# Late token rows of a hybrid attention and state-space layer: squares in mid step, normalising and differences behind the step's last read, row stores and reloads in the next step

## Chip, cores and metric

One core of one Trainium2 chip. The metric is the device time of one execution in microseconds. Three runs of the kernel before took 2194.19, 2194.35 and 2195.32 us; their median, 2194.35, is the time that is compared.

## What is computed

One decoder layer on 2048 tokens of 1024 features, in float32. The part that matters here comes first:

```
u    = rms_norm(x, norm_pre_w)                # per token: x * rsqrt(mean(x*x) + eps) * w
proj = einsum('bsd,de->bse', u, w_in)         # 2048 x 1024 times 1024 x 6672
q, k, v, g_attn, z, xbc, dt_raw = split(proj)
```

Behind it come a causal depthwise convolution of xbc, dilated windowed attention over q, k and v, a chunked state-space scan, gates, an output projection, a second norm and the residual. The change touches none of that.

## The kernel before

All five engines run lists of instructions written out by hand, in order, and meet only at semaphores. The projection, `project`, takes the first 1119 us. Attention and scan follow it.

**The projection as steps.** The tokens are taken in two halves of 1024 (8 tiles of 128, `HT`), the output features in pairs of 128. One **step** n is one pair for one half: 26 steps for each half, in the order of `ORDERS`; the first half begins with q q q q x v x k. Each step is one 2 x 2 block product in Strassen's manner (Winograd's form): seven products in place of eight, in the order A11, S2, A12, S3, S1, A22, S4 (numbered 0 to 6). Each product is twelve matmuls of 128x128 by 128x512 (`dozen`, L1124 to L1126), since every operand is split into a high and a low part: high by high, high by low and low by high, for four slices of the contraction. Products rotate over four PSUM banks, so a product waits until the one four before it has been read.

**Engines in a step n.**

- PE (`tensor`, `multiply`): the seven products. Among its waits: A22 waits for VectorE's S2 read of this step (L1151), S4 for its A12 read (L1153), S1 for ACT's copy of A11 (L1149, made at L696).
- ACT (`scalar`): the copy `read_first` of this step's A11 product, and `high(0..6, n + 1)`, the rounded high part of the seven weight operands of the next step (L676), each as soon as the product that used the buffer is done.
- POOL (`gpsimd`): `sums(n)` and `last_sum` (weight sums, L587 to L596), and `low(o, n)`, weight less its high part, for the next step (L603).
- DVE (`vector`): the reads of the products with the additions that combine them (L902, L908), in the order S2, A12, S3, S1 twice, A22, S4, into `fm` (or `conv_in` for x, b and c).
- SP (`sync`): at the head of step n it waits for the sixth subtraction of this step's weights (L496), loads the weights of step n + 2 (1 MB), and stores the features of step n - 1 where they are q or k (`store_fm`, 2 x 512 KB). The A12 read of a q step waits for this store (`free_fm`), as both steps use one pair of buffers. All of these DMAs stand in one queue, in order.

**The late token rows.** The activations of the first half are prepared before the steps. Those of the second half (token tiles 8 to 15) are prepared during steps 0 to 3: `PREP` gives step j the two tiles 8 + 2j and 9 + 2j, which come to the two rooms `x_tok[0]` and `x_tok[1]`. For each tile:

1. ACT `square` (L680, L683): squares, their sum and the root.
2. DVE `normalise` (L858, L860): reciprocal, then x * inv_rms * w in place.

Then for the pair:

3. DVE `late_sums` (L889 to L894): four differences of 128x512 into `conv_in`.
4. SP `store_rows` (L435): four stores, 1.75 MB in all, of the rows to DRAM (`rows`).
5. SP waits until they have landed (L531), since the next pair comes to the same rooms, and loads it (`load_x`, L410, 2 x 512 KB). The first pair is loaded before the steps.

From step 25 on, the rows are loaded again and transposed. In the kernel before, 1 and 2 stand at the head of ACT's and DVE's step n, 3 behind DVE's S2 read of the step, 4 and 5 in SP's step n. Step 4 (`first_conv`) is the first that writes its products to `conv_in`, from its A12 read on; so at the head of DVE's step 4 stand a wait until all rows have landed (L1051) and two small memsets.

The line numbers in the profile are those of the kernel before:

Of the kernel before, what the change touches and what calls it, by code (L numbers as in the profile page):

```python
# [27 lines left out]
CONV_K = 4  # L28
# [107 lines left out]
HT = HALF // P  # L136
LANES = 4
# [55 lines left out]
def project(nc, sems, dram, first, x, norm_pre_w, w_in, conv_w, conv_b, dt_bias, a_log):  # L193
# [4 lines left out]
    with ExitStack() as ctx:  # L198
# [11 lines left out]
        first_conv = next(s.n for s in steps if s.conv)  # L210
# [21 lines left out]
        conv_in = [sb(f"conv_in{b}", [P, CONV_K - 1 + HALF]) for b in range(2)]  # L232
# [46 lines left out]
        prep_out = sem("prep_out")  # L279
# [22 lines left out]
        padded = sem("padded")  # L302
# [103 lines left out]
        def sync(sp):  # L406
# [86 lines left out]
            for s in steps:  # L493
                n = s.n
                last, last2 = (steps[n - 1] if n else None), (steps[n - 2] if n > 1 else None)
                sp.wait_ge(lo_made, PRODUCTS * n + 6)  # L496
                if n + 2 < STEPS:
                    load_w(n + 2)
                else:
                    if n + 2 == STEPS:  # L500
                        for b in range(2):
                            sp.wait_ge(fm_out[b], 32 * sum(t.stored for t in steps[:LAST - 2] if t.set == b))
                    head, at = (("q", 0), ("k", D_ATTN))[n + 2 - STEPS]
                    for rows in (slice(0, HEAD_DIM), slice(HEAD_DIM, P)):
                        sp.dma_start(first.raw[head][rows, :], dram["feat"][at:at + HEAD_DIM, :])\
                          .then_inc(first.raw_in[head], 16)
                if last is not None and last.kind in "qk":
                    sp.wait_ge(dve_read, READS * n)
                    for b in range(2):
                        store_fm(last, b)  # L510
                if n == 1:
                    sp.wait_ge(dt_read, 2)
                    sp.dma_start(dram["dt"][0:2 * SSM_HEADS, 0:HALF], dt_early_out[0:2 * SSM_HEADS, :])\
                      .then_inc(dt_stored, 16)
                if n == DT_STEP + 1:
                    store_dt()
                if n == DT_STEP + 2:
                    load_dt()
                if n == DT_STEP + 6:
                    store_cum()  # L520
                if last is not None and last.kind == "g":
                    sp.wait_ge(gated, 2 * last.gates + 2)
                    for b in range(2):
                        store_fm(last, b)
                for part in due(n, 0):
                    store_tok(*part)
                if n in PREP:
                    j = PREP[n]
                    store_rows(j)
                    if j + 1 < LANES:  # L530
                        sp.wait_ge(prep_out, 64 * (j + 1))  # L531
                        for i in range(2):
                            load_x(HT + 2 * (j + 1) + i)
                if n == TURN - 2:
                    for b in range(2):
                        sp.wait_ge(tok_out[b], 16 * turns0)
                    sp.wait_ge(conv_done, 2 * conv0)
                    sp.wait_ge(prep_out, 64 * LANES)
                    for r in range(6):
                        load_stage(r)  # L540
                if n == TURN - 1:
                    sp.wait_ge(gated, 2 * gates0)
                    for r in range(6, len(stage) + 3 * LANES):
                        load_stage(r)
                if n == TURN:
                    for r in range(len(stage) + 3 * LANES, START):
                        load_stage(r)
                for part in due(n, 3):
                    store_tok(*part)
                if last2 is not None and last2.kind in "bc":  # L550
                    sp.wait_ge(conv_done, 2 * last2.convs + 2)
                    for b in range(2):
                        store_fm(last2, b)
# [112 lines left out]
        def scalar(act):  # L666
            def high(o, n):

                if n >= STEPS:
                    return  # L670
                act.wait_ge(w_landed[n % 2], 16 * (n // 2 + 1))
                if n:
                    act.wait_ge(product, PRODUCTS * (n - 1) + o + 1)
                if o in (S1, S2, S3, S4):
                    act.wait_ge(sums_made, 4 * n + {S1: 1, S2: 2, S3: 3, S4: 4}[o])
                act.activation(wh[o][:, :, :], source(o, n), ACT.Copy).then_inc(hi_made, 1)  # L676

            def square(i):
                act.wait_ge(rows_in[lane(i)], x_count(i))
                act.activation(squares[:, :], x_room(i), ACT.Square, accum_out=sum_sq[:, i:i + 1])\  # L680
                   .then_inc(squared, 1)
                act.wait_ge(squared, i + 1)
                act.activation(root[:, i:i + 1], sum_sq[:, i:i + 1], ACT.Sqrt, bias=eps[:, 0:1],  # L683
                               scale=1.0 / D_MODEL).then_inc(rooted, 1)
# [56 lines left out]
            def reload(n, o):  # L741

                if (n, o) in RELOAD:
                    op = RELOAD[n, o]
                    act.wait_ge(product, PRODUCTS * (TURN - 1) + op + 1)
                    for j in range(LANES):
                        token_high(START + op * LANES + j, (op, j))
# [64 lines left out]

            for s in steps:
                n = s.n
                if n in PREP:
                    for half in range(2):
                        square(HT + 2 * PREP[n] + half)
                conv = conv_behind(n)
                if conv:
                    first_tap(*conv)  # L820
                if n:
                    read_first(s)
                high(0, n + 1)
                for part in due(n, 0):
                    collect(*part)
                reload(n, 0)
                high(1, n + 1)
                reload(n, 1)
                high(2, n + 1)
                reload(n, 2)  # L830
                if conv:
                    conv_tanhs(*conv)
                high(3, n + 1)
                for part in due(n, 3):
                    collect(*part)
                if n == LAST:
                    take_high("k")
                    take_high("q")
                if n == DT_STEP + 3:
                    dt_exps()  # L840
                if n == DT_STEP + 4:
                    dt_log()
                reload(n, 3)
                high(4, n + 1)
                reload(n, 4)
                high(5, n + 1)
                high(6, n + 1)
                reload(n, 6)
                if n == DT_STEP:
                    read_dt_late()  # L850
                if s.gz:
                    gate_tanhs(s)

        def vector(dve):
# [93 lines left out]
            def reload(n, o):  # L948

                if (n, o) in RELOAD:  # L950
                    op = RELOAD[n, o]
                    for j in range(LANES):
                        token_low(START + op * LANES + j, (op, j))
# [87 lines left out]
            for s in steps:  # L1041
                n = s.n
                last = steps[n - 1] if n else None
                conv = conv_behind(n)
                if n in PREP:
                    for half in range(2):
                        normalise(HT + 2 * PREP[n] + half)
                if last is not None and last.gz:
                    gate(last)
                if n == first_conv:  # L1050
                    dve.wait_ge(prep_out, 64 * LANES)  # L1051
                    for b in range(2):
                        dve.memset(conv_in[b][:, 0:CONV_K - 1], 0.0).then_inc(padded, 1)
                    dve.wait_ge(padded, 2)
                if conv:
                    if conv[1] == 0:
                        bring(conv[0])
# [6 lines left out]
                else:  # L1064
                    dve.wait_ge(dve_read, READS * n)
                read(s, S2, u2[:, :], c1[:, :])
                if n in PREP:
                    late_sums(PREP[n])
                if n == LAST:
                    count_patterns()  # L1070
                if n == DT_STEP + 3:
# [3 lines left out]
                if n == DT_STEP + 5:  # L1075
                    take_softplus()
                reload(n, 1)
                if s.conv:
                    if s.convs:
                        dve.wait_ge(conv_step, 8 * (s.convs - 1) + 4)  # L1080
                    dve.wait_ge(gated, 2 * s.gates)
                else:
                    free_fm(dve, s, 0)
# [29 lines left out]
                                    .rearrange("p (i c) -> p c i", c=CLASSES)).then_inc(first.q_sorted, 1)  # L1113
                dve.wait_ge(dve_read, READS * n + 5)
                read(s, S4, put(s, 0, 1), u2[:, :])
                reload(n, 6)
                if s.conv and s.half == 0:
                    save(s)
# [1525 lines left out]
```

## Time and profile before

| | |
|---|---|
| median of three runs | 2194.35 us (2194.19 to 2195.32) |
| the profiled execution | 2193.86 us, of which the span is 2192.1 us |
| PE busy | 2131.7 us, 97% of the span |
| POOL busy | 1443.0 us, 66% |
| DVE busy | 1374.5 us, 63% |
| ACT busy | 1039.6 us, 47% |
| granted TensorE clock | 0.989 of full speed, mean |
| moved by DMA | 288.23 MB, mean 131 GB/s |

The profile is of one execution. A busy time is the union of an engine's instructions; an engine waiting at a semaphore is idle. Where PE is the engine that is nearly always busy, the time of the kernel is the sum of its instructions and its gaps, so what matters is where its gaps are and what ended each. In a timeline a row begins with start and duration in us, and ends in brackets with the idle time before it and what ended it. A matmul's duration (0.39 us) includes its way through the array; the next one starts 0.23 us after it.

### The profile page before, as it was taken

Reading aid. Unit: us, or ns where it says so; the run is one execution under the profiler, and the core shown is the slowest. Engines: PE = TensorE matmul, PEld = TensorE weight load, DVE = VectorE, ACT = ScalarE, POOL = GpSimd, SP = SyncE. Lnnn points to the kernel's source line nnn. Section 1 sums busy time; section 2 is a strip of 40 time slices with the busy share of each in tenths; the row PEclk is TensorE's granted clock in tenths of the full one; section 3 lists DMA queues with packets and bytes.
Section 4 is the critical chain, followed back from the end, with each engine's and each line's share of the span. In section 5 each row is a group of like instructions: output and inputs, shape, how many; then the busy total and the mean of one; then the engine's idle time right before and its main releaser. Section 6 shows DMA issues by size and latency. Waiting matters only on the chain.

```text
span 2192.1 us, 34748 instructions
## 1 busy us (share of the span) xinstructions
PE 2131.7 (97%) x12009; PEld 1824.1 (83%) x12009; DVE 1374.5 (63%) x2581; ACT 1039.6 (47%) x2412; POOL 1443.0 (66%) x877
## 2 busy tenths in 40 slices
PE   6999999999999999999999999999997999999998
PEld 4778888888888887888889999999996788888877
DVE  7656666444556665363477777777777866766662
ACT  5334444343433443344357777777775622332231
POOL 5778888777678987777845564655642555655552
PEclk9999999999999999999999999999998899999999
DMA  4552333333623333343375656556547444434431
GB/s 152 198 182 88 111 109 116 115 97 122 224 94 99 96 125 106 109 122 97 115 168 127 155 135 145 120 146 155 135 110 250 153 140 145 139 125 135 135 104 58
DMA packets 261564, 288.23 MB, mean 131 GB/s; under 512 B 78516, under 2 KB 229232, under 8 KB 253328
## 3 DMA queue, kind: packets, MB, share of 16 engines
q1 hardware_dynamic: 260384, 278.68, 43.1%
q0 software_dynamic: 1008, 7.34, 0.8%
q8 instruction: 98, 1.61, 0.3%
q14 instruction: 74, 0.61, 0.1%
HBM read 195.80 MB, written 81.53 MB: 127 GB/s over the span
## 4 chain that ended last, share of the span: by engine, by line
PE 87%; DVE 4%; issue 3%; ACT 3%; DMA 2%; POOL 1%; SPq 0%; DVEq 0%; POOLq 0%; ACTq 0%
PE mm L1124 14%; PE mm L1126 14%; PE mm L1125 14%; PE ps_o L1885 9%; PE ps_t L1872 5%; PE ps_out L2481 5%; PE ps_out L2482 5%; PE ps_out L2488 5%; PE ps_s L1864 4%; PE ps_s L1865 3%; PE ps_y L2523 2%; PE turn L1226 2%; PE ps_state L2513 1%; PE ps_y L2504 1%; DMA tok_tile<-in_x_dram 1%
## 5 line engine op out<-in xcount | busy, mean ns | idle before, releaser
L1124 PE MATMUL mm<-b_hi,w_hi 128*128 128x512 f32 x1456 | 572.3, 393 | 8.3 <-DVE fm L902 6.5
L1126 PE MATMUL mm<-b_hi,w_lo 128*128 128x512 f32 x1456 | 567.9, 390 | 0.0
L1125 PE MATMUL mm<-b_lo,w_hi 128*128 128x512 f32 x1456 | 567.4, 390 | 0.0
L603 POOL TENSOR_TENSOR w_lo<-w_raw,w_hi 128x512 fp32r<-128x512 f32 x208 | 301.3, 1456 | 79.7 <-ACT w_hi L676 72.0
L1124 PEld LDWEIGHTS mm<-b_hi,w_hi 128*128 128x128 f32 x1456 | 273.9, 188 | 66.3 <-issue 10.4
L1126 PEld LDWEIGHTS mm<-b_hi,w_lo 128*128 128x128 f32 x1456 | 273.8, 188 | 57.6
L1125 PEld LDWEIGHTS mm<-b_lo,w_hi 128*128 128x128 f32 x1456 | 274.1, 188 | 55.6
L676 ACT ACTIVATE w_hi<-w_raw 128x512 fp32r<-128x512 f32 x208 | 130.8, 630 | 261.3 <-PE mm L1126 240.8
L1872 PE MATMUL ps_t<-ident_b,probs 128*128 128x128 f32 x1136 | 213.5, 278 | 6.3 <-ACT probs L1797 5.0
L902 DVE SCALAR_TENSOR_TENSOR fm<-mm,u 128x512 f32<-128x512 f32 x120 | 92.3, 769 | 181.9 <-PE mm L1126 181.7
L2481 PE MATMUL ps_out<-wo_hi,mix_hi 128*128 128x512 f32 x480 | 193.9, 404 | 1.3 <-ACT mix_hi L2374 1.3
L603 POOL TENSOR_TENSOR w_lo<-s_two,w_hi 128x512 fp32r<-128x512 f32 x104 | 143.6, 1381 | 73.6 <-ACT w_hi L676 73.6
L2482 PE MATMUL ps_out<-wo_lo,mix_hi 128*128 128x512 f32 x480 | 187.3, 390 | 0.0
L1727 DVE COPY probs_t<-ps_t 128x256 f32<-128x256 f32 (+3 forms) x384 | 172.2, 449 | 5.9 <-PE ps_t L1872 4.6
L1885 PE MATMUL ps_o<-v_cls,probs_t 128*128 128x64 f32 x1280 | 171.6, 265 | 0.0
L676 ACT ACTIVATE w_hi<-s_two 128x512 fp32r<-128x512 f32 x104 | 65.8, 632 | 210.0 <-PE mm L1126 137.1
L1885 PEld LDWEIGHTS ps_o<-v_cls,probs_t 128*128 128x128 f32 x1280 | 163.8, 192 | 0.0
L939 DVE SCALAR_TENSOR_TENSOR fm<-conv_in,taps,fm 128x1024 f32<-128x1024 f32 x72 | 146.2, 2030 | 21.1 <-ACT fm L721 19.4
L1872 PEld LDWEIGHTS ps_t<-ident_b,probs 128*128 128x128 f32 x1136 | 137.4, 141 | 25.8 <-ACT probs L1797 13.3
L1679 DVE CUSTOM_DVE_ANT_0 masked<-ps_s,near_mask 128x256 f32<-128x256 f32 (+1 forms) x256 | 106.4, 416 | 81.8 <-PE ps_s L1865 71.6
L1679 DVE CUSTOM_DVE_ANT_0 masked<-ps_s,class_mask 128x128 f32<-128x128 f32 (+3 forms) x256 | 123.9, 488 | 50.1 <-PE ps_s L1865 40.9
L1797 ACT ACTIVATE probs<-masked,cls_out 128x128 f32<-128x128 f32 (+3 forms) x256 | 141.5, 555 | 19.6 <-DVE cls_out L1679 19.6
(266 smaller groups left out, 4460.9 us busy)
## 6 DMA issues: line engine op xcount, KB each, us to landing
w_raw<-in_w_in_dram SPq DMA_DIRECT2D x52, 1024.0 KB, 5.3
feat<-fm SPq DMA_DIRECT2D x56, 512.0 KB, 5.0
tok<-tok_tile SPq DMA_DIRECT2D x52, 512.0 KB, 3.5
raw_q<-feat SPq DMA_DIRECT2D x32, 512.0 KB, 5.8
raw_k<-feat SPq DMA_DIRECT2D x32, 512.0 KB, 6.4
cum_b<-cum_scratch SPq DMA_DIRECT2D x16, 1024.0 KB, 7.5
cls_nat<-cls_out SPq DMA_DIRECT2D x64, 132.0 KB, 2.7
v_cls<-tok SPq DMA_DIRECT2D x64, 128.0 KB, 4.0
```

The costliest lines, as they stand in the source:

```text
L603: pool.tensor_tensor(wl[o][:, :, :], source(o, n), wh[o][:, :, :].bitcast(F32), ALU.subtract)\
L676: act.activation(wh[o][:, :, :], source(o, n), ACT.Copy).then_inc(hi_made, 1)
L939: dve.scalar_tensor_tensor(out=out, in0=src, scalar=tap, in1=out, op0=ALU.mult, op1=ALU.add)\
L1124: pe.matmul(bank, w_hi[:, k, :], bh[o][:, k, :], start=(opens and k == 0), stop=False)
L1125: pe.matmul(bank, w_hi[:, k, :], bl[o][:, k, :], start=False, stop=False)
L1126: last = pe.matmul(bank, w_lo[:, k, :], bh[o][:, k, :], start=False, stop=(closes and k == KH - 1))
L1679: dve.tensor_tensor_reduce(out=masked[p % RING][:, 0:u.width], in0=ps_s[p % S_BANKS][:, 0:u.width], in1=u.mask, scale=1.0, scalar=3e38, op ...
L1727: copy_probs(dve, pair, p, lambda o, i: dve.tensor_copy(o, i))
L1872: last = pe.transpose(ps_t[p % 2][:, j * P:(j + 1) * P], probs[p % RING][:, j * P:(j + 1) * P], ident[:, :])
L1885: last = pe.matmul(ps_o[u.group % 2][:, (u.s % GROUP) * HEAD_DIM:(u.s % GROUP + 1) * HEAD_DIM], probs_t[p % RING][:, j * P:(j + 1) * P], u ...
L2481: pe.matmul(ps_out[h][:, :], mix_hi[:, kk, :], wo_hi[:, kk, cols_h], start=(kk == 0), stop=False)
L2482: pe.matmul(ps_out[h][:, :], mix_hi[:, kk, :], wo_lo[kk][:, cols_h], start=False, stop=False)
```

## The change

What belongs to the late token rows is moved within the three lists of ACT, DVE and SP. Nothing is added or removed, and every instruction and its waits stay as they are.

- ACT: the squares of step n move from the head of the step to behind `high(4, n + 1)`.
- DVE: `normalise` and `late_sums` of step n move behind the last read (S4) of the step. In step 4 the wait for the stored rows and the memsets move from the head of the step to behind the S2 read, ahead of the A12 read.
- SP: `store_rows(j)`, the wait for it and the loads of the next pair move from step j to step j + 1.

```diff
--- before.py
+++ after.py
@@ -524,8 +524,8 @@
                         store_fm(last, b)
                 for part in due(n, 0):
                     store_tok(*part)
-                if n in PREP:
-                    j = PREP[n]
+                if n - 1 in PREP:
+                    j = PREP[n - 1]
                     store_rows(j)
                     if j + 1 < LANES:
                         sp.wait_ge(prep_out, 64 * (j + 1))
@@ -812,9 +812,6 @@
 
             for s in steps:
                 n = s.n
-                if n in PREP:
-                    for half in range(2):
-                        square(HT + 2 * PREP[n] + half)
                 conv = conv_behind(n)
                 if conv:
                     first_tap(*conv)
@@ -842,6 +839,9 @@
                     dt_log()
                 reload(n, 3)
                 high(4, n + 1)
+                if n in PREP:
+                    for half in range(2):
+                        square(HT + 2 * PREP[n] + half)
                 reload(n, 4)
                 high(5, n + 1)
                 high(6, n + 1)
@@ -1042,16 +1042,8 @@
                 n = s.n
                 last = steps[n - 1] if n else None
                 conv = conv_behind(n)
-                if n in PREP:
-                    for half in range(2):
-                        normalise(HT + 2 * PREP[n] + half)
                 if last is not None and last.gz:
                     gate(last)
-                if n == first_conv:
-                    dve.wait_ge(prep_out, 64 * LANES)
-                    for b in range(2):
-                        dve.memset(conv_in[b][:, 0:CONV_K - 1], 0.0).then_inc(padded, 1)
-                    dve.wait_ge(padded, 2)
                 if conv:
                     if conv[1] == 0:
                         bring(conv[0])
@@ -1064,8 +1056,6 @@
                 else:
                     dve.wait_ge(dve_read, READS * n)
                 read(s, S2, u2[:, :], c1[:, :])
-                if n in PREP:
-                    late_sums(PREP[n])
                 if n == LAST:
                     count_patterns()
                 if n == DT_STEP + 3:
@@ -1075,6 +1065,11 @@
                 if n == DT_STEP + 5:
                     take_softplus()
                 reload(n, 1)
+                if n == first_conv:
+                    dve.wait_ge(prep_out, 64 * LANES)
+                    for b in range(2):
+                        dve.memset(conv_in[b][:, 0:CONV_K - 1], 0.0).then_inc(padded, 1)
+                    dve.wait_ge(padded, 2)
                 if s.conv:
                     if s.convs:
                         dve.wait_ge(conv_step, 8 * (s.convs - 1) + 4)
@@ -1113,6 +1108,10 @@
                                     .rearrange("p (i c) -> p c i", c=CLASSES)).then_inc(first.q_sorted, 1)
                 dve.wait_ge(dve_read, READS * n + 5)
                 read(s, S4, put(s, 0, 1), u2[:, :])
+                if n in PREP:
+                    for half in range(2):
+                        normalise(HT + 2 * PREP[n] + half)
+                    late_sums(PREP[n])
                 reload(n, 6)
                 if s.conv and s.half == 0:
                     save(s)
```

## Rows read from the trace of the kernel before

**Rows 1.** The page: each engine's busy time, share of the span and instructions.

```profile
...
PE 2131.7 (97%) x12009; PEld 1824.1 (83%) x12009; DVE 1374.5 (63%) x2581; ACT 1039.6 (47%) x2412; POOL 1443.0 (66%) x877
...
```

**Rows 2.** Waits of PE, 60 to 160 us: total, times, longest.

```profile
...
PE mm L1124 <- DVE fm L902: 6.5, 4, 2.8
...
```

**Rows 3.** Timeline of PE around S4: start, duration, instruction, idle time before.

```profile
...
68.38 0.39 PE L1126 MATMUL mm<-b_hi,w_lo 128*128 128x512 f32 x1
69.50 0.47 PE L1124 MATMUL mm<-b_hi,w_hi 128*128 128x512 f32 x1 [0.73 <-DVE fm L902]
...
133.82 0.47 PE L1124 MATMUL mm<-b_hi,w_hi 128*128 128x512 f32 x1 [1.53 <-DVE fm L902]
...
```

**Rows 4.** Timeline of DVE, 46 to 156 us, same columns.

```profile
...
47.17 0.69 DVE L879 TENSOR_TENSOR fm<-fm,u 128x512 f32<-128x512 f32 x1
...
57.25 0.16 DVE L858 RECIPROCAL stat<-stat 128x1 f32<-128x1 f32 x1 [2.05 <-ACT stat L683]
57.45 2.27 DVE L860 SCALAR_TENSOR_TENSOR tok_tile<-tok_tile,stat,fm 128x1024 f32<-128x1024 f32 x1
...
61.88 0.68 DVE L902 SCALAR_TENSOR_TENSOR u<-mm,c 128x512 f32<-128x512 f32 x1
62.48 1.18 DVE L889 TENSOR_TENSOR conv_in<-tok_tile 128x512 f32<-128x512 f32 x1
...
67.09 1.66 DVE L894 TENSOR_TENSOR conv_in<-tok_tile,conv_in 128x512 f32<-128x512 f32 x1
...
79.94 0.16 DVE L858 RECIPROCAL stat<-stat 128x1 f32<-128x1 f32 x1 [6.62 <-ACT stat L683]
...
81.53 1.28 DVE L860 SCALAR_TENSOR_TENSOR tok_tile<-tok_tile,stat,fm 128x1024 f32<-128x1024 f32 x1
82.73 0.68 DVE L902 SCALAR_TENSOR_TENSOR u<-mm,c 128x512 f32<-128x512 f32 x1
...
87.95 1.66 DVE L894 TENSOR_TENSOR conv_in<-tok_tile,conv_in 128x512 f32<-128x512 f32 x1
...
110.61 1.64 DVE L894 TENSOR_TENSOR conv_in<-tok_tile,conv_in 128x512 f32<-128x512 f32 x1
...
131.41 1.66 DVE L894 TENSOR_TENSOR conv_in<-tok_tile,conv_in 128x512 f32<-128x512 f32 x1
...
136.90 0.69 DVE L902 SCALAR_TENSOR_TENSOR fm<-mm,u 128x512 f32<-128x512 f32 x1 [0.71 <-PE mm L1126]
140.72 0.07 DVE L1053 MEMSET conv_in<- 128x3 f32 x2 [3.13 <-DMA rows<-conv_in]
...
155.94 0.69 DVE L902 SCALAR_TENSOR_TENSOR conv_in<-mm,u 128x512 f32<-128x512 f32 x1 [2.10 <-PE mm L1126]
```

**Rows 5.** Timeline of ACT: first square and copy of step 1.

```profile
...
78.43 1.06 ACT L680 ACTIVATE half_tanh<-tok_tile 128x1024 f32<-128x1024 f32 x1 [5.20 <-DMA tok_tile<-in_x_dram]
...
81.18 0.58 ACT L696 ACTIVATE c<-mm 128x512 f32<-128x512 f32 x1
...
```

**Rows 6.** Timeline of SP's queue: issues of the x loads, a weight load.

```profile
...
74.71 0.81 SPq L410 DMA_DIRECT2D tok_tile<-in_x_dram  x2
...
97.30 0.81 SPq L410 DMA_DIRECT2D tok_tile<-in_x_dram  x2
...
118.20 0.81 SPq L410 DMA_DIRECT2D tok_tile<-in_x_dram  x2
...
136.72 0.38 SPq L413 DMA_DIRECT2D w_raw<-in_w_in_dram  x1
...
```

**Rows 7.** Timeline of POOL: its first subtraction in step 1.

```profile
...
82.42 1.56 POOL L603 TENSOR_TENSOR w_lo<-w_raw,w_hi 128x512 fp32r<-128x512 f32 x1 [3.77 <-ACT w_hi L676]
...
```

**Rows 8.** The page's part 6: KB each, median us from issue to landing.

```profile
...
w_raw<-in_w_in_dram SPq DMA_DIRECT2D x52, 1024.0 KB, 5.3
feat<-fm SPq DMA_DIRECT2D x56, 512.0 KB, 5.0
...
```

**Rows 9.** Feature stores at L423, 40 to 160 us: time to landing.

```profile
...
DMA to landing us min/median/max: 7.6/9.0/9.7
```

## The prediction

> **What bounds the kernel now.** I read the page first: TensorE (PE) is busy in 97% of the span [rows 1], so only an idle stretch of PE can be won back. Then the waits of PE between 60 and 160 us, where the change acts: it waited four times for a VectorE (DVE) read at L902, 6.5 us in all, 2.8 at the longest [rows 2]. PE's timeline gives the true loss. Matmuls start 0.23 us apart, so the last product of step 0 (S4) should have started at 68.61 and started at 69.50 [rows 3]: 0.89 us. A step is seven products; an undisturbed one takes 155.94 - 136.90 = 19.04 us from one S4 read to the next [rows 4]. From 69.50 to the S4 of step 4 (155.94 less the 3.08 us by which the read at 136.90 trails its product's start at 133.82, so 152.86) are 83.36 us for four steps, 7.2 more than 4 x 19.04. So **8.1 us** are lost, 0.37% of the time, and no more can be won.
>
> Why they are lost is read in DVE's timeline [rows 4]. Each of steps 0 to 3 normalises two tiles, does the S2 read and then four differences (L889 to L894) before the A12 read for which S4's product waits. The last difference ends at 68.75, 89.61, 112.25 and 133.07: cycles of 20.9, 22.6 and 20.8 us against a step of 19.04. What sets that cycle is a **ring through memory**, read from SyncE's (SP's) queue and the scalar engine (ACT) [rows 5, 6]: differences ready, stores of the four rows, their landing, x loads into the same rooms, squares, normalise, differences. The stores take 74.71 - 68.75 = 5.96, 97.30 - 89.61 = 7.69, 118.20 - 112.25 = 5.95 and, in the last round, 140.72 - 133.07 = 7.65 us: mean 6.8. The load takes 78.43 - 74.71 = 3.7. From its landing to the end of both squares is 81.18 - 78.43 = 2.75. From there to the end of the differences is 89.61 - 81.18 = 8.43, with the S2 read's 0.6 in it. The ring is longer than a step, whatever the place of its parts in the step.
>
> **The change, part by part.** (a) *The PE stalls of steps 0 to 3 lose their old cause*: reads S2 and A12 of a step no longer stand around the differences. Gain as above, at most 8.1.
>
> (b) *Squares* (2.75 us a pair, same instructions) go behind ACT's fifth weight part. In step 0 ACT is idle there; price nothing, as the next part waits for its product anyway. In steps 1 to 3 ACT waits there for the x loads. What queues behind are the last two weight parts of the next step and the copy that PE's S1 waits for. Two parts and the copy, 0.6 each, end 1.9 us after the squares, about 2 us before the S1 product that wants the copy by the sum below; POOL's sixth subtraction ends 2.9 after the squares, over 6 before its product. Price nothing; if the squares come more than 2 us later than in the sum, PE waits for the copy at S1 and no longer for DVE at A22, one in place of the other.
>
> (c) *Normalise and differences* start after the S4 read. In step 0 that read starts 3.1 us after the product at 68.61 and ends at 72.35. Normalising two tiles took 61.88 - 57.25 = 4.63 us in step 0 with POOL busy, and 82.73 - 79.94 = 2.8 in step 1 while POOL idled until 82.42 [rows 4, 7]; at 72.35 POOL has its last subtraction and the three weight sums of the next step in a row, so 4.6. Differences 68.75 - 62.48 = 6.27. First set ready: 72.35 + 4.63 + 6.27 = **83.25** (before: 68.75). Bounds 81.4 to 83.3.
>
> (d) *The ring* keeps every member except the S2 read. After the squares: 8.43 - 0.6, plus what the second normalise pays if POOL runs beside it, 2.27 - 1.28 = 1.0 at most [rows 4]; the sixth weight part frees POOL 0.6 us after the squares, so I take 0.4: 8.2 (bounds 7.3 and 8.8). Ring: 6.8 + 3.7 + 2.75 + 8.2 = 21.45.
>
> (e) *SP's queue.* Load of weights (1 MB) and the two feature stores (1 MB) stood behind the x loads; now they are released by the sixth subtraction, some 2.9 us after the squares, just ahead of the row stores, which come at 8.25. By themselves they land 5.3 and 5.0 us after issue [rows 8]; behind the x load the features took 9.0 [rows 9]. One behind another they end 8 us after their issue, 11 after the squares, so their tail meets the row stores. Nothing before shows the sum: bounds 0 (nearest: 5.96 in the round whose queue was empty) and 2 us (near the 9.0). I take 0.5, nearer the empty case, in the last two rings and the last store. The A12 read also waits for that landing, at about 11 + 0.7; S4's product wants it at 11.8. A slip there is absorbed, because the next stall is counted from the ring.
>
> (f) *A new wait.* The S2 read now stands behind the differences of the step before, and the product A22 waits for it: the read ends 0.75 after them. In step 1 that is 84.0 against 68.61 + 6 x 2.72 = 84.9: no stall. In step 2 it is 105.6 against 104.0, and then each ring is 2.9 longer than a step: 1.6, 2.9 and 2.9 us are paid again. (g) *The wait for the last row stores* stood at the head of step 4 with DVE idle. It now stands before the A12 read of step 4, with all reads of that step behind it, and the last set is later. From the landing it takes two memsets of 0.07 with their wait, 0.3 as an estimate, a read of 0.7 [rows 4], and 0.15 until the product starts (67.09 + 1.66 + 0.7 = 69.4 against 69.50 in step 0): 1.15.
>
> **Sum.** Last differences: 83.25 + 21.45 + 2 x 21.95 = 148.6. S4 of step 4 starts at 148.6 + 7.3 + 1.15 = 157.05, against 152.86: **4.2 us later**. From there each step hangs on PE as before. The profiled execution took 2193.86 us (span 2192.1 and 1.8 around it) and would take 2198.1; the median of the runs lies 0.5 higher, so 2194.35 + 4.2 = 2198.5.
>
> The Trainium skill's page SBUF — State Buffer (Who interferes with whom) says that a VectorE instruction with two SBUF inputs and a GpSimd one that reads SBUF exclude each other for a whole instruction, whoever starts first. The rows agree: 1.28 alone, 2.27 beside POOL. By that rule POOL's waiting subtraction would go first and each ring be about 0.6 longer than my 8.2 makes it, and the sum 2 us more.
>
> **Rivals.** *Slow port, long tail (slower):* the row stores queue fully behind weights and features, at SP's queue: 2 us each in place of 0.5, three times: +4.5, 2203.0. For it speaks that the 7.65 round had a weight load at 136.72 in its middle [rows 6]; against, that the 7.69 round had none and was as slow. It decides from a tail of about 0.6 us upward.
> *Quick stores (no difference):* every round at 5.96 and no tail: ring 20.6, last differences 145.05, S4 at 152.15, 0.7 us earlier: 2193.7. Against it: two of four rounds were slow.
> *Differences freed of POOL (faster):* a difference cost 0.69 us with POOL idle and 1.66 beside it [rows 4]. POOL idles while ACT waits for x, so it might miss half of them, 2.0 us of a set: ring 19.5, last differences 81.3 + 58.5 = 139.8, S4 at 147.7, 5.1 earlier: 2189.2. Against it: POOL's last two subtractions and three sums are released by the very squares that release DVE, and outlast the differences. If all of it went, 8 us would come back and the time be 2186; that needs a ring under 19.04.
> That the change doesn't do what it says: the orders on ACT, DVE and SP are written out by hand, and the diff moves all three, so I give it nothing.
>
> **How the numbers follow.** The forecast case (ring paces PE, last store exposed) has 0.62; its own range is +1 to +7, half of it below +4.4. Long tail 0.10, quick stores 0.18, freed differences 0.10. 0.2% of 2194, 4.4 us, is what a measurement can tell from no change. Faster 0.10; same 0.31 + 0.18 = 0.49; slower 0.31 + 0.10 = 0.41. The range for 8 in 10 runs from 2192, which takes in most of the quick case, to 2202.5, short of the full tail.
>
> **What would show it.** Right: no wait of PE at S4 in steps 0 and 1; waits at A22 in steps 2, 3 and 4 of about 1 to 3 us each; one of some 5 us at S4 of step 4 behind the row stores; the first differences ending near 83 and the following ones 21 to 22.5 us apart; ACT waiting 6 to 10 us for x between its fifth and sixth weight parts; the last row store near 156. Wrong: PE without a gap from 70 to 160 us; a ring under 20 us; differences at 0.7 us each; a wait of PE for POOL's subtractions or ACT's copy, which I priced at nothing; or a difference in time that lies after step 5.

## The result, and the profile after

Eight runs of each kernel, side by side: 2201.69 us (median, 2199.89 to 2204.82) against 2194.27 (2193.15 to 2195.32). The ratio is 1.0036, with an interval from 1.0027 to 1.0045. The changed kernel is **slower by 7.4 us**, 0.36% by the ratio, and no run of the changed kernel was as fast as the slowest of the kernel before.

The page of the changed kernel, to be read beside [rows 1]. One line fewer stands ahead of PE's code, so L1123 here is L1124 there:

```profile
span 2199.0 us, 34747 instructions
...
PE 2134.4 (97%) x12009; PEld 1825.9 (83%) x12009; DVE 1378.7 (63%) x2581; ACT 1038.9 (47%) x2412; POOL 1443.8 (66%) x877
...
```

The span is 6.9 us longer and PE is busy 2.7 us longer with the same 12009 instructions. So part of the loss is not waiting: some matmuls ran slower, as shown below. The waits of PE from 50 to 180 us, beside [rows 2] (total, times, longest):

```profile
...
PE mm L1123 <- DVE u L902: 5.7, 3, 2.7
PE mm L1123 <- DVE conv_in L902: 4.9, 1, 4.9
...
```

The waits at S4 for an A12 read have gone. In their place stand three waits for the S2 read (at A22 of steps 2, 3 and 4) and one of 4.9 us for the A12 read of step 4. DVE's timeline, beside [rows 4]:

```profile
...
71.45 0.69 DVE L902 SCALAR_TENSOR_TENSOR fm<-mm,u 128x512 f32<-128x512 f32 x1 [2.10 <-PE mm L1125]
...
81.89 1.67 DVE L894 TENSOR_TENSOR conv_in<-tok_tile,conv_in 128x512 f32<-128x512 f32 x1
...
96.39 1.28 DVE L860 SCALAR_TENSOR_TENSOR tok_tile<-tok_tile,stat,fm 128x1024 f32<-128x1024 f32 x1
97.71 1.67 DVE L889 TENSOR_TENSOR conv_in<-tok_tile 128x512 f32<-128x512 f32 x1
...
102.81 1.67 DVE L894 TENSOR_TENSOR conv_in<-tok_tile,conv_in 128x512 f32<-128x512 f32 x1
...
107.36 0.69 DVE L902 SCALAR_TENSOR_TENSOR fm<-mm,c 128x512 f32<-128x512 f32 x1 [2.28 <-DMA feat<-fm]
...
125.07 1.64 DVE L894 TENSOR_TENSOR conv_in<-tok_tile,conv_in 128x512 f32<-128x512 f32 x1
...
147.70 1.65 DVE L894 TENSOR_TENSOR conv_in<-tok_tile,conv_in 128x512 f32<-128x512 f32 x1
...
157.02 0.07 DVE L1071 MEMSET conv_in<- 128x3 f32 x2 [7.07 <-DMA rows<-conv_in]
...
163.00 0.69 DVE L902 SCALAR_TENSOR_TENSOR conv_in<-mm,u 128x512 f32<-128x512 f32 x1 [2.64 <-PE mm L1125]
...
```

The S4 read of step 0 comes at 71.45, so step 0 has lost nothing. The last difference of each set ends at 83.56, 104.48, 126.71 and 149.35: rings of 20.9, 22.2 and 22.6 us. The read at 107.36 waited 2.3 us for features. The last rows land at 157.02, and DVE has waited 7.1 us for them. The S4 read of step 4 comes at 163.00 against 155.94 before: 7.1 us, the whole of the difference in span. Behind it nothing is lost or won.

SP's queue, beside [rows 6]:

```profile
...
89.75 0.81 SPq L410 DMA_DIRECT2D tok_tile<-in_x_dram  x2
98.85 0.38 SPq L413 DMA_DIRECT2D w_raw<-in_w_in_dram  x1
99.27 1.05 SPq L423 DMA_DIRECT2D feat<-fm  x2
104.50 0.80 SPq L435 DMA_DIRECT2D rows<-tok_tile  x2
...
111.74 0.81 SPq L410 DMA_DIRECT2D tok_tile<-in_x_dram  x2
...
134.40 0.81 SPq L410 DMA_DIRECT2D tok_tile<-in_x_dram  x2
...
```

Row stores take 89.75 - 83.56 = 6.2, 111.74 - 104.48 = 7.3, 134.40 - 126.71 = 7.7 and, in the last round, 157.02 - 149.35 = 7.7 us. Weights and features (98.85, 99.27) now go out over 5 us ahead of the row stores (104.50). ACT, beside [rows 5], and POOL's first instruction behind the squares:

```profile
...
93.29 1.06 ACT L680 ACTIVATE half_tanh<-tok_tile 128x1024 f32<-128x1024 f32 x1 [7.62 <-DMA tok_tile<-in_x_dram]
...
96.04 0.61 ACT L676 ACTIVATE w_hi<-w_raw 128x512 fp32r<-128x512 f32 x1
...
118.29 0.61 ACT L676 ACTIVATE w_hi<-w_raw 128x512 fp32r<-128x512 f32 x1
...
```

```profile
...
96.73 2.09 POOL L603 TENSOR_TENSOR w_lo<-w_raw,w_hi 128x512 fp32r<-128x512 f32 x1 [8.15 <-ACT w_hi L676]
...
```

ACT waits 7.6 us for x behind its fifth weight part (8.7 and 9.1 in the next two steps), the squares take 2.75 us as before, and from their end to the end of the differences are 104.48 - 96.04 = 8.44 us.

The unexpected part is what PE did behind the wait at S4 of step 4: its first matmul there, and the granted clock in stretches of 2 us (columns after the stretch: its length, busy time of PE, PEld, DVE, ACT and POOL with instructions, PEclk, share of the DMA engines, GB/s):

```profile
...
157.98 0.77 PE L1123 MATMUL mm<-b_hi,w_hi 128*128 128x512 f32 x1 [4.87 <-DVE conv_in L902]
...
```

```profile
...
156.00:158.00 2.00, 0.02 (x1) 0.05 (x1) 0.93 (x4) 0.00 (x0) 2.00 (x2) 0.50 0.03 12
158.00:160.00 2.00, 2.00 (x5) 1.61 (x6) 1.97 (x4) 0.00 (x0) 1.48 (x2) 0.50 0.04 8
160.00:162.00 2.00, 2.00 (x7) 1.52 (x6) 0.35 (x1) 0.00 (x0) 0.00 (x0) 0.50 0.54 133
...
```

PEclk fell to 0.50, which is 1.2 GHz, while PE waited, and stayed there until about 161.9. The matmuls start 0.43 us apart in place of 0.23; from the first to the read of the product are 163.00 - 157.98 = 5.0 us in place of 3.1. That wait cost 1.9 us beyond its own length. The same happened behind the wait of 2.7 us at A22 of step 3 (1.7 us by the starts of the matmuls), but there the ring was late anyway and PE only waited less in step 4:

```profile
...
127.45 0.47 PE L1123 MATMUL mm<-b_hi,w_hi 128*128 128x512 f32 x1 [2.69 <-DVE u L902]
...
128.00:130.00 2.00, 2.00 (x6) 1.62 (x5) 0.00 (x0) 1.10 (x2) 2.00 (x2) 0.50 1.03 421
...
```

The longest wait of the kernel before is of the same length, at S4 of step 2, and the clock stayed at 1.00 behind it:

```profile
...
113.00 0.47 PE L1124 MATMUL mm<-b_hi,w_hi 128*128 128x512 f32 x1 [2.76 <-DVE fm L902]
...
114.00:116.00 2.00, 2.00 (x10) 1.69 (x9) 1.37 (x3) 0.00 (x0) 1.90 (x2) 1.00 1.01 395
...
```

### The profile page after: what moved, and what is told of

The parts are those of the page before. It is cut to its first block, busy times and chain, and to the rows that moved or that the text cites. A ratio compares the mean times of both kernels' runs of the same rounds, so it can differ in the third digit from the quotient of the medians.

```text
span 2199.0 us, 34747 instructions
## 1 busy us (share of the span) xinstructions
PE 2134.4 (97%) x12009; PEld 1825.9 (83%) x12009; DVE 1378.7 (63%) x2581; ACT 1038.9 (47%) x2412; POOL 1443.8 (66%) x877
## 4 chain that ended last, share of the span: by engine, by line
PE 87%; DVE 4%; issue 3%; ACT 3%; DMA 2%; POOL 1%; SPq 0%; DVEq 0%; POOLq 0%; ACTq 0%
PE mm L1123 14%; PE mm L1125 14%; PE mm L1124 14%; PE ps_o L1884 9%; PE ps_t L1871 5%; PE ps_out L2480 5%; PE ps_out L2481 5%; PE ps_out L2487 5%; PE ps_s L1863 4%; PE ps_s L1864 3%; PE ps_y L2522 2%; PE turn L1225 2%; PE ps_state L2512 1%; PE ps_y L2503 1%; DMA tok_tile<-in_x_dram 1%
## 5 line engine op out<-in xcount | busy, mean ns | idle before, releaser
L1123 PE MATMUL mm<-b_hi,w_hi 128*128 128x512 f32 x1456 | 573.9, 394 | 11.9 <-DVE u L902 5.7
L1124 PE MATMUL mm<-b_lo,w_hi 128*128 128x512 f32 x1456 | 568.4, 390 | 0.0
L1123 PEld LDWEIGHTS mm<-b_hi,w_hi 128*128 128x128 f32 x1456 | 274.8, 189 | 70.0 <-issue 8.8
L1124 PEld LDWEIGHTS mm<-b_lo,w_hi 128*128 128x128 f32 x1456 | 275.0, 189 | 55.9
L1678 DVE CUSTOM_DVE_ANT_0 masked<-ps_s,class_mask 128x128 f32<-128x128 f32 (+3 forms) x256 | 124.0, 488 | 49.5 <-PE ps_s L1864 40.5
```

The source lines that it names most:

```text
L1123: pe.matmul(bank, w_hi[:, k, :], bh[o][:, k, :], start=(opens and k == 0), stop=False)
L1124: pe.matmul(bank, w_hi[:, k, :], bl[o][:, k, :], start=False, stop=False)
L1678: dve.tensor_tensor_reduce(out=masked[p % RING][:, 0:u.width], in0=ps_s[p % S_BANKS][:, 0:u.width], in1=u.mask, scale=1.0, scalar=3e38, op ...
```

## Experiments

Each is compared with runs of the kernel before on the same chip. The number with a sign is the difference of the medians. The changed kernel stands at +7.4; it was not run again beside the experiments, so "less than the changed kernel" compares two such differences. The traces are of one execution each.

### The last wait alone

```diff
+        def diff_rooms(j):
+            if j == LANES - 1:
+                return half_tanh[:, :], fm1[1][:, :]
+            return conv_in[0][:, 0:HALF], conv_in[1][:, 0:HALF]
...
                 if n == first_conv:
-                    dve.wait_ge(prep_out, 64 * LANES)
+                    dve.wait_ge(prep_out, 64 * (LANES - 1))
```

The stores read the same rooms, and the first users of `half_tanh` and `fm1[1]` in step 5 wait for them.

> The changed kernel, with the last set of differences (step 3) written to two rooms that nothing uses in step 4, so that the A12 read of step 4 waits for no store. My theory (the ring through memory is a loss of its own; on top of it stand the wait for the last rows, 4.9 us at S4 of step 4, and a TensorE clock at 0.5 for the nine matmuls behind that wait, 9 x 0.20 = 1.8 us): the waits at A22 stay (1.2, 2.7, 1.7), S4 of step 4 starts near 152.9 in place of 157.98 with the clock at 1.00, and the time falls by 5.1 + 1.8 = 6.9 from 2201.7 to 2194.8, level with the kernel before. Rival (the wait only hides the next late thing, weights or POOL in step 5): 2199 or more, with a new wait of PE near 155.

Measured: 2197.01 against 2193.44, ratio 1.0013 (1.0003 to 1.0022), +3.6: 3.8 less than the changed kernel, of 6.9 expected. DVE around step 4:

```profile
...
148.91 1.64 DVE L906 TENSOR_TENSOR fm<-tok_tile,half_tanh 128x512 f32<-128x512 f32 x1
...
151.22 0.69 DVE L914 SCALAR_TENSOR_TENSOR conv_in<-mm,c 128x512 f32<-128x512 f32 x1
...
158.71 0.69 DVE L914 SCALAR_TENSOR_TENSOR conv_in<-mm,u 128x512 f32<-128x512 f32 x1 [2.12 <-PE mm L1137]
...
```

PE's wait at S4 is gone, those at A22 stay (6.5 us in three): the A12 read follows the S2 read at once (151.22). The S4 read comes at 158.71, 4.3 earlier than in the changed kernel. What is missing: the differences end at 150.55, 1.2 later, since one store took 8.4 us; and the clock fell all the same, behind the waits of 2.7 and 2.3 us at A22 of steps 3 and 4, 1.6 us each time. **The wait for the last rows costs about what it was priced at** (4.3 + 1.2, less the 0.3 that the last fall of the clock cost less, is 5.2 against 5.1); **the lower clock is not tied to that wait.** The rival falls, as no new wait appears.

### The features' bytes in SP's queue

```diff
                 dst, src = dram["feat"][rows, s.half * HALF:(s.half + 1) * HALF], fm[s.set][b][:, :]
+                if s.n < LANES:
+                    dst, src = dst[:, 0:P], src[:, 0:P]
...
```

This kernel leaves out seven eighths of eight feature stores and fills their place in steps 12 to 15 with other data.

> The changed kernel, with the feature stores of steps 0 to 3 an eighth of their size (the rest of those rows is filled later with other data, so q of the first half is not computed right). My theory (the row stores stand in SP's queue behind the features, which is why they take 7.3, 7.7 and 7.7 us in place of 6.2): they fall to 6.2 to 6.6, DVE's waits for the features before A12 (2.3 and 2.7) go, S4 of step 4 starts some 3.5 us earlier, time 2198, or 2196.5 if the shorter wait keeps the clock up. Rival (a row store takes 6 or 7.7 by itself, as two of four did before): stores unchanged, 2201.7.

Measured: 2195.92 against 2193.44, ratio 1.0009 (1.0000 to 1.0019), +2.5, nearest to the 2196.5 of my theory, though the clock fell twice (behind waits of 3.4 and 1.9 us). SP's x loads (each is issued when the rows have landed) and DVE:

```profile
...
132.89 0.81 SPq L411 DMA_DIRECT2D tok_tile<-in_x_dram  x2
...
```

```profile
...
123.43 1.66 DVE L903 TENSOR_TENSOR conv_in<-tok_tile,conv_in 128x512 f32<-128x512 f32 x1
...
146.14 1.64 DVE L903 TENSOR_TENSOR conv_in<-tok_tile,conv_in 128x512 f32<-128x512 f32 x1
...
153.76 0.07 DVE L1080 MEMSET conv_in<- 128x3 f32 x2 [5.38 <-DMA rows<-conv_in]
...
```

Row stores: 132.89 - 125.09 = 7.8 in the third round and 153.76 - 147.78 = 6.0 in the last; 6.1 and 5.9 in the first two. Three of four fell to 6, one stayed at 7.8. Both sides have something. In the traces of the two kernels and of the other runs that store all four rows together, the 8 stores that had weights and full features issued some 5 us ahead took 7.3 to 8.4 us. Of the 13 that had no full features within 10 us ahead and nothing issued into them, 11 took 5.9 to 6.4 and two 7.7 to 7.8 (one here, one in the kernel before). So behind the features a store takes 1.3 us longer or more, and now and then one is slow with no features about. The waits for features are gone from DVE.

### The wait and memsets back at the head of step 4

```diff
                 if last is not None and last.gz:
                     gate(last)
+                if n == first_conv:
+                    dve.wait_ge(prep_out, 64 * LANES)
...
                 reload(n, 1)
-                if n == first_conv:
-                    dve.wait_ge(prep_out, 64 * LANES)
...
```

> The changed kernel with one part undone: the wait for the last rows and the two memsets stand at the head of step 4 again, before the S2 read. My theory: the rows land at 157.0 as before, so the S2 read ends at 157.9 and A22 of step 4 starts at 158.0 in place of 150.1, S4 one product later than now: slower by 2.7 to 3.3, near 2204.7; so this part of the change saves what it costs in the kernel before, where it is free. Rival (the place of the wait does not matter): 2201.7.

Measured: 2204.37 against 2193.44, ratio 1.0048 (1.0033 to 1.0063), +10.9, so 3.5 more than the changed kernel, where 2.7 to 3.3 were expected. The intervals of the two ratios overlap; in the traces the S4 read of step 4 comes 2.7 us later (165.69 against 163.00).

```profile
...
PE mm L1123 <- DVE u L902: 13.9, 3, 9.9
...
```

One wait of PE, 9.9 us at A22 of step 4, replaces two of 1.7 and 4.9. So the part of the change that moved the wait behind the S2 read is a saving; it softens what the other parts made.

### POOL held: port or queue

```diff
                 for o in range(PRODUCTS):
+                    if o == S4 and n - 1 in PREP:
+                        pool.wait_ge(sums_late, 4 * n)
                     low(o, n)
```

> The changed kernel, with POOL's seventh subtraction of the next weights (and the sums behind it) held until the differences of the step are made. Port theory (differences at 1.7 us beside POOL set the ring): differences fall to some 0.7 each, each ring gets 2.9 shorter, last differences near 136, S4 of step 4 near 145, time 2187. Queue theory, which I now hold (from the sixth subtraction on, weights, features and row stores follow one another without a gap in the DMA queue, so the landing of the rows hangs on the squares of the step and not on the differences): differences shorten as well, but the row stores take longer by nearly as much; first set near 78, last near 142, rows landed near 153, S4 of step 4 near 154: time near 2198.

Measured: 2196.97 against 2193.44, ratio 1.0015 (1.0005 to 1.0025), +3.5. The last differences and the landing of the last rows, the x loads, and the end of the squares of step 1 (ACT's sixth weight part follows them at once):

```profile
...
77.22 0.69 DVE L896 TENSOR_TENSOR conv_in<-tok_tile,conv_in 128x512 f32<-128x512 f32 x1
...
97.09 0.69 DVE L896 TENSOR_TENSOR conv_in<-tok_tile,conv_in 128x512 f32<-128x512 f32 x1
...
140.64 0.69 DVE L896 TENSOR_TENSOR conv_in<-tok_tile,conv_in 128x512 f32<-128x512 f32 x1
...
152.03 0.07 DVE L1073 MEMSET conv_in<- 128x3 f32 x2 [10.09 <-DMA rows<-conv_in]
...
```

```profile
...
107.27 0.81 SPq L410 DMA_DIRECT2D tok_tile<-in_x_dram  x2
...
129.66 0.81 SPq L410 DMA_DIRECT2D tok_tile<-in_x_dram  x2
...
```

```profile
...
91.33 0.61 ACT L678 ACTIVATE w_hi<-w_raw 128x512 fp32r<-128x512 f32 x1
...
```

A difference takes 0.69 us in place of 1.67, and the sets end at 77.9, 97.8, 118.9 and 141.3. Yet the row stores take 7.1, 9.5, 10.8 and 10.7 us. From the end of the squares to the landing are 107.27 - 91.33 = 15.9 us (16.0 in the two rounds behind it); in the changed kernel 111.74 - 96.04 = 15.7 and 134.40 - 118.29 = 16.1. **That stretch did not get shorter with the differences**, though they ended 2 to 3 us sooner behind the squares. That it is the queue that holds it, weights, features and rows following each other, fits the run with small features, where two of three such stretches took 14.3 and 14.4 us. The S2 reads were in time in every step, so no wait at A22 was left, but PE waited 7.5 us for the last rows. This trace is of the fastest of ten runs (2193.58, 3.4 below their median), so the others lost something that it does not show. The port theory wanted 2187, the queue theory 2198.

### The ring cut

```diff
+            def store_kept(j):
+                sp.wait_ge(normed, HT + 2 * j + 2)
+                for at, width, src in ((0, 2, x_tok[0]), (2, 1, x_tok[1][:, BANK:HALF])):
+                    sp.dma_start(rows_of[j, :, at * BANK:(at + width) * BANK], src).then_inc(kept_out, 16)
...
-                    store_rows(j)
+                    sp.wait_ge(sums_late, 4 * (j + 1))
                     if j + 1 < LANES:
-                        sp.wait_ge(prep_out, 64 * (j + 1))
+                        sp.wait_ge(kept_out, 32 * (j + 1))
                         for i in range(2):
                             load_x(HT + 2 * (j + 1) + i)
+                    store_sums(j)
```

`store_kept` takes the two kept rows, `store_sums` the four differences; the next set waits for it (`prep_out`, 32 per set) before it writes to `conv_in`. In the changed kernel `store_kept` first stood at the head of SP's step, ahead of the weight load:

> The changed kernel with the ring cut: the kept rows (x_tok, 0.75 MB) are stored as soon as they are normalised, ahead of weights and features, with a semaphore of their own; the next x loads are issued as soon as the differences are made, ahead of the stores of the differences. My theory: the ring falls to some 15 us, under a step, no wait at A22 in any step; differences end 19 us apart; what is left is the wait for the last differences' stores at S4 of step 4, 3 us or so: S4 of step 4 near 148, time 2190 (11.8 less than the changed kernel). Rival (DVE and POOL work set the pace, not memory): waits at A22 stay, 2198 or more.

Measured: 2200.56 against 2193.02, ratio 1.0034 (1.0020 to 1.0047), +7.5, where -4.4 (11.8 less than the changed kernel) was expected: **no gain, my expectation was wrong**. PE's waits, SP's issues and DVE's A12 read of step 1:

```profile
...
PE mm L1132 <- DVE fm L911: 6.4, 3, 2.4
...
```

```profile
...
77.87 0.81 SPq L434 DMA_DIRECT2D rows<-tok_tile  x2
78.73 0.79 SPq L414 DMA_DIRECT2D w_raw<-in_w_in_dram  x1
79.56 1.53 SPq L424 DMA_DIRECT2D feat<-fm  x2
...
```

```profile
...
90.29 0.69 DVE L911 SCALAR_TENSOR_TENSOR fm<-mm,c 128x512 f32<-128x512 f32 x1 [5.06 <-DMA feat<-fm]
...
```

No wait at A22 is left, so the ring is cut. But SP now waits for the normalising before it issues weights (78.73) and features (79.56), 7 us later than in the changed kernel; the features land at 90.2, the A12 read waits 5.1 us for them, and S4 for the read, in steps 1, 2 and 3. The wait for the last rows at S4 of step 4 was 3.3 us, as expected, and behind three of the four waits (2.4, 2.2 and 3.3 us) the clock fell as well, 1.6 us each time. With the last rooms added as well:

> The changed kernel with the cut ring and the last differences in rooms of their own (both edits together). My theory: PE without a gap from 55 to 160 us, S4 of step 4 at 144.8, all of the 8.1 us of the kernel before are won: 2186.2. Rival (something else becomes late once the ring is short, the features before the A12 read first): 2188 or more, with waits of PE at S4.

Measured: 2195.86 against 2193.02, ratio 1.0010 (1.0001 to 1.0019), +2.8, so 9.7 us more than my theory said. The waits at S4 of steps 1 to 3 are the same (6.8 us in all), the one of step 4 is gone. The rival that named the features was right. A wait of 2.1 us there had the lower clock behind it, the next one of 2.2 had not. Then the kept rows were stored behind weights and features:

> As the run with the cut ring and the last rooms, but with the stores of the kept rows behind the weight load and the features in SP's queue, so that SP's wait for the normalised rows holds nothing back. My theory (there the features came 7 us too late for the A12 read, since SP waited for the normalising first): DVE waits no more than 1 us for features, differences end 83.5, 102.7, 121.7 and 140.8, no wait of PE at S4 and at most 0.5 us at A22: 2185 to 2187, level with the kernel before with the cut ring. Rival (normalising and differences behind the S4 read cost by their place, since the S2 read then ends only 0.6 us before its product is due): waits of PE at A22 of 1 us and more in each step, 2189 or more.

Measured: 2186.58 against 2194.09, ratio 0.9967 (0.9955 to 0.9979), **-7.5**.

```profile
...
PE mm L1142 <- DVE u L921: 1.6, 1, 1.6
```

The time is as expected, the way to it not quite. One wait of 1.6 us at A22 is left where at most 0.5 was expected, and the A12 reads of steps 2 and 3 waited 2.4 us for features where at most 1 was expected. The sets end at 83.5, 100.9, 122.1 and 143.3: in the last two rounds the kept rows, now behind weights and features, landed 9.0 and 8.2 us after their issue (96.78 to 105.78, 118.81 to 126.97), and the ring still takes 21.2 us. With four rounds the short first one (17.3 us) hides that; each further round would pay some 2 us (an estimate, 21.2 less 19.04). The place of the normalising behind the S4 read is thus not what costs time. And the kernel before, with the ring cut and nothing else moved:

> The kernel before with the same cut of the ring and nothing else moved: squares, normalising and differences stay at the head of the step. If the ring was the whole cause of the loss before: the waits of steps 1 to 3 at S4 go (1.5, 2.8, 1.5), that of step 0 (0.9) stays, since it comes of DVE's late start: 7.2 less than before, 2187.1. If the place in the step was the cause: still 1 to 3 us at S4 in each step, 2191 or more.

Measured: 2185.98 against 2193.02, ratio 0.9966 (0.9954 to 0.9979), **-7.0**, the fastest median of all.

```profile
...
PE mm L1132 <- DVE fm L910: 0.6, 1, 0.6
```

```profile
...
66.82 1.67 DVE L902 TENSOR_TENSOR conv_in<-tok_tile,conv_in 128x512 f32<-128x512 f32 x1
...
84.21 1.67 DVE L902 TENSOR_TENSOR conv_in<-tok_tile,conv_in 128x512 f32<-128x512 f32 x1
...
103.25 1.67 DVE L902 TENSOR_TENSOR conv_in<-tok_tile,conv_in 128x512 f32<-128x512 f32 x1
...
122.28 1.67 DVE L902 TENSOR_TENSOR conv_in<-tok_tile,conv_in 128x512 f32<-128x512 f32 x1
...
```

The sets end at 68.5, 85.9, 104.9 and 124.0, the last ones 19.04 us apart, which is PE's own step. One wait of 0.6 is left, in step 0. So the ring was the cause of what the kernel before lost in steps 1 to 3; 7.2 us were expected.

### One part of the change at a time

> The kernel before with one part of the change alone: row stores and reloads in SP's step j + 1, squares, normalising and differences left at the head of step j. Theory: the row stores then wait for the sixth subtraction and, as features follow the S4 read, leave some 7 us after the differences and behind 2 MB in the queue: ring near 30 us, PE waits 10 us at S4 of steps 1, 2 and 3: 25 to 32 us slower than the kernel before, near 2221. Rival (the order of SP's queue hardly matters, the DVE order does): within 5 us of the kernel before.

Measured: 2224.50 against 2194.09, ratio 1.0139 (1.0120 to 1.0157), +30.4, as expected in size but not in place:

```profile
...
PE mm L1124 <- ACT c L696: 26.7, 3, 9.4
...
```

PE waits at S1 for ACT's copy (three times, up to 9.4 us) and hardly at S4 (1.8 us in all): the squares stand at the head of ACT's step and hold the copy behind the late x loads.

> The changed kernel with SP's part undone: row stores and reloads again in SP's step j. SP then stands in step j until the differences (now in step j + 1) are made and stored, and weights and features go out behind the x loads. Theory: the features land some 16 us after the differences, the A12 read and S4 of the next step wait for them, the step grows to some 32 us: PE waits over 10 us at S4 of steps 1, 2 and 3: 30 to 45 us slower than the kernel before, near 2232. Rival (features have slack): within 5 us of the changed kernel.

Measured: 2240.81 against 2194.09, ratio 1.0213 (1.0194 to 1.0232), +46.7, somewhat over the expected 30 to 45. DVE's waits for features:

```profile
...
DVE fm L902 <- DMA feat<-fm: 50.8, 3, 17.3
...
```

These two have two runs each, far beyond the noise. The parts on SP and on the engines hang together: the one alone costs four times as much as all of them, the others without it six times.

## Why the prediction was right, and where it was not

The time, 2201.7, lies in the range given (2192 to 2202.5), 0.8 below its upper end. 4.2 us were forecast and 7.4 measured, and "slower" had 0.41 against 0.49 for "same". The mechanism was the forecast case: the ring paces PE, and the last store is exposed. The missing part was the clock.

- **First differences** 83.25: measured 83.56. Normalising cost 2.27 + 2.13 beside POOL, as priced. The four differences took 6.77 us in place of 6.27, as the first of them took 1.66 in place of 1.18, and the read ended 0.2 sooner.
- **Rings** 21.45, 21.95, 21.95: measured 20.9, 22.2, 22.6, in sum 65.8 against 65.35.
- **Row stores**: 6.8 and then 7.3 were taken; measured 6.2, 7.3, 7.7, 7.7. The total was right and its make-up was not: a store without a tail takes 6.0 (the run with small features), the tail behind features is 1.3 to 1.7, not 0.5. That the mean of 6.8 covered for it is luck.
- **Squares to differences** 8.2: measured 8.44. The rule of the Trainium skill's page SBUF — State Buffer (Who interferes with whom), whoever starts first excludes the other, would have given 8.8 with POOL first, as the prediction took it. What the rows show: the second normalise started at 96.39 and ran its 1.28 us undisturbed; POOL's subtraction, begun at 96.73 while it ran, took 2.09 in place of 1.3, and the difference begun at 97.71, while that ran, took 1.67 in place of 1.19 before. The exclusion agrees; it was DVE, not POOL, that came first. So the 0.4 that the prediction put on the second normalise was paid, as 0.5, by the first difference.
- **New waits at A22**: 1.6, 2.9 and 2.9 were expected, 1.2, 2.7 and 1.7 are shown. The third is shorter only because PE was itself late by its lower clock.
- **Wait for the last rows**: 4.8 by the sum (157.05 less 152.2, where four steps from 68.61 and the three waits at A22 would put that product), 4.87 measured; S4 of step 4 starts at 157.98, 0.9 later than the sum has it: 0.75 from the last differences (149.35 in place of 148.6), 0.4 from the last store, and 0.2 back between landing and product.
- **The step that failed** is the sentence "From there each step hangs on PE as before": S4 of step 4 was taken to run at full speed. The clock had fallen while PE waited (PEclk 0.50), and its nine slow matmuls added 1.9 us, for which the sum had no term. 4.2 + 0.9 + 1.9 = 7.0, against the measured 7.1 at the S4 read.
- **Weights, sums and copy** (priced at nothing): no wait of PE for them appeared.
- **Rivals**: quick stores were refuted by the stores. The long tail wanted stores of 8.8 us (6.8 and 2) and 2203.0; they took 7.3 to 7.7, so its time lies nearer to the measured one than the forecast does only because the clock added what the tail did not. Differences freed of POOL did not come by themselves (1.67 us each); forced by the hold on POOL, they gave 3.9 us less than the changed kernel and not a faster kernel than before: the sets ended sooner and the row stores took up to 3 us longer.

What the case leaves open: what sets whether a given wait lowers the clock was not tried by itself, so the 1.9 us are read from the starts of the matmuls and not from a run without them.

## What to carry to other kernels

When work that is off the bound engine is moved, look first for the ring it belongs to. Here two tiles went through store, reload, squares and differences in 21 us against a step of 19, and moving the whole ring within the step changed which product waited, and left the wait for the last store exposed where DVE had been idle before. Taking the store that does not depend on the last computation out of the ring, and issuing the next load ahead of the stores that do, won 7.0 us in the kernel before. The changed one, with the kept rows stored behind the weights and rooms of their own for the last differences, came to 7.5 us less than the kernel before, so the place of the work in the step cost nothing that could be measured.

A wait in a queue holds everything behind it: the same cut won nothing where SP waited for the normalising ahead of the weight load and the features. And where a transfer stands behind others in a queue, a faster producer may only lengthen it: here differences that ended 2 to 3 us sooner behind the squares left the landing where it was.

## What the runs showed of the hardware

- TensorE's granted clock fell to 0.50 around waits of PE of 1.9 to 14.6 us, but not around each: one of 2.76 us in the kernel before and one of 2.16 in the cut ring with the last rooms did nothing, one of 2.69 in the changed kernel cost 1.7 us and one of 2.13, a step earlier in that same run with the last rooms, 1.6. All these lie between 60 and 200 us, where no wait up to 1.8 us had a fall behind it. In the twelve traces a fall there cost 1.3 to 2.9 us of slow matmuls (starts 0.43 apart in place of 0.23) after PE resumed. A short wait may cost nearly twice its length.
- The spread from run to run differed and was not explained: the cut ring with the last rooms took 2189.6 to 2198.1 in eleven runs, the cut ring in the changed kernel, with waits of like length, 2199.8 to 2201.9 in five, and the cut ring in the kernel before, with one wait of 0.6 us, 2184.9 to 2187.3 in five.
- VectorE and GpSimd slowed each other: a difference of 128x512 took 0.69 us with POOL idle and 1.64 to 1.78 beside it, POOL's subtraction of that size 1.29 alone and up to 2.3 beside VectorE.
- A row store of 1.75 MB with no full features within 10 us ahead of it and nothing issued into it took 5.9 to 6.4 us in eleven of 13 cases and 7.7 to 7.8 in two; what made the two slow was not settled.
